# Second FFN up, rounds 3 to 10: the convolution's unit as a block product of seven half-token products

### What is the reference?

```python
h = rms_norm_2(x, ffn_norm_g[l]) * (1 + scale_f) + shift_f
u, v = jnp.split(h @ w_up[l], 2, axis=-1)
u = causal_depthwise_conv(u, conv_w[l], conv_b[l])
x = x + gate_f * ((jax.nn.silu(u) * v) @ w_down[l])
```

### Which lines change?

The u unit of a round is a matrix of 256 output columns by 512 tokens with a depth of 1024. In rounds 3 to 10 (r from R0 = 2 to R1 = 10, counted from zero) it is taken as a product of 2x2 blocks: weights in blocks of 128 columns by half the depth, tokens in blocks of half the depth by 256 tokens. Seven block products (in the form with shared sums) replace eight. Each has four 128x128 weight blocks, each with three matmuls of 256 tokens. Four of the seven take sums of token blocks (t_sum 0 to 3), which are made and split once, in rounds 1 and 2, by VectorE, GpSimd and ScalarE; two of them lie over xT, which goes to DRAM before and comes back after. Four of the seven take sums of weight blocks, which VectorE makes anew in each round, in place of the raw weights. ScalarE copies two products, and VectorE adds them into the blocks of the result in PSUM. The v tiles are as before, and the first of them is cut into parts that stand between the products. The loops are unrolled on all engines. The diff, cut to its core:

```diff
+R0, R1 = 2, FT // 2 - 1
+IN_ORDER = (1, 5, 6, 2, 7, 3, 4)
...
+def half_slot(r, j):
+    q = (7 * (r - R0) + IN_ORDER.index(j)) % 4
+    return q // 2, slice(q % 2 * 4, q % 2 * 4 + 4)
...
+        t_at = [(ada_at, ada_at + 4096), (x_at, x_at + 4096), (x_at + 8192, x_at + 12288),
+                (G0 + 4 * T * 2 * R1, G0 + 4 * T * (FT + 2 * R1))]
+        t_hi = [sb(f"t{n + 1}_hi", [P, 4, HALF], F32R, at=t_at[n][0])[:, :, :] for n in range(4)]
+        t_lo = [sb(f"t{n + 1}_lo", [P, 4, HALF], F32R, at=t_at[n][1])[:, :, :] for n in range(4)]
+        t_sum = [sb(f"t{n + 1}_sum", [P, 4, HALF], at=t_at[n][1])[:, :, :] for n in range(4)]
+        g_prod = sb("g_prod", [P, FT, T], at=G0 + 4 * FT * T)
+        w_sum = hn[:, 0, :].rearrange("p (k n) -> p k n", k=4)
+        five = [rstd[:, n * HALF:(n + 1) * HALF] for n in range(2)]
...
+        def w_of(r, j):
+            return {1: w_block(r, 0, 0), 2: w_block(r, 0, 1), 3: w_block(r, 0, 1), 4: w_block(r, 1, 1),
+                    5: w_sum, 6: w_block(r, 0, 0), 7: w_block(r, 1, 0)}[j]
...
+        one_at = psum[:, 4 * 512 + HALF:5 * 512]
+        c12_at = psum[:, 5 * 512:5 * 512 + HALF]
+        c21_at = psum[:, 6 * 512 + HALF:7 * 512]
+        c22_at = psum[:, 7 * 512:7 * 512 + HALF]
+        five_at = psum[:, 7 * 512 + HALF:8 * 512]
+        B11, B12, B21, B22 = [(slice(4 * kh, 4 * kh + 4), slice(th * HALF, th * HALF + HALF)) for kh in range(2) for th in range(2)]
...
-            with sp.Fori(0, FT // 2) as i:
-                for half in range(2):
-                    n = u0 + half
-                    sp.wait_ge(lo_done, i * 4 + (2 * n - 2))
-                    sp.dma_start(raw[n % 2][:, :].rearrange("p (k n) -> p k n", k=KD),
-                                 k_tiles(w, 0, KD, i * 256 + half * FFN)).then_inc(raw_in[n % 2], 16)
-            for n in range(S_DOWN2 // 2, S_END // 2):
+            for n in range(u0, u0 + 2):
+                unit(n)
+            sp.wait_ge(freed["dve"], FREED[S_OUT2 + KD - 1][1])
+            for half in range(2):
+                ks = slice(4 * half, 4 * half + 4)
+                sp.dma_start(x_kept[:, ks, :], xT[:, ks, :]).then_inc(x_saved, 16)
+            for n in range(u0 + 2, u0 + 2 * R0 + 2):
+                unit(n)
+            for r in range(R0, R1):
+                unit(u0 + 2 * r + 3)
+                unit(u0 + 2 * r + 2)
...
+            def product_lo(r, j):
+                w, ks = half_slot(r, j)
+                pool.wait_ge(hi_done, SPLIT_NO[r, j])
+                pool.tensor_tensor(w_lo[w][:, ks, :], w_of(r, j), w_hi[w][:, ks, :].bitcast(F32), ALU.subtract).then_inc(lo_done, 1)
...
+            def third_sum():
+                pool.wait_ge(half_lo, 3 * PIECES)
+                pool.wait_ge(x_saved, LANDED + 32)
+                out = t_sum[2]
+                pool.tensor_tensor(out, h_hi[:, B22[0], B22[1]].bitcast(F32), h_hi[:, B12[0], B12[1]].bitcast(F32),
+                                   ALU.subtract).then_inc(t3_summed, 1)
+                pool.wait_ge(t3_summed, ONCE + 1)
+                pool.tensor_tensor(out, out, h_lo[:, B22[0], B22[1]].bitcast(F32), ALU.add).then_inc(t3_summed, 1)
+                pool.wait_ge(t3_summed, ONCE + 2)
+                pool.tensor_tensor(out, out, h_lo[:, B12[0], B12[1]].bitcast(F32), ALU.subtract).then_inc(t3_summed, 1)
...
-            with pool.Fori(0, FT // 2 - 1) as i:
-                for j in range(4):
-                    lo(None, S_UP2 + j, i * 4 + (S_UP2 + j + 5))
-            for s in range(S_DOWN2, S_END):
-                lo(s)
+            for x in SPLITS[S_UP2 + 4:]:
+                if x == up_tile(R0 - 1, 1, 0):
+                    third_sum()
+                if x in range(S_END):
+                    lo(x)
+                else:
+                    product_lo(*x)
...
+            def copy_one(r):
+                after_product(act, r, 1)
+                act.wait_ge(freed["dve"], FREED[up_tile(r - 1, 0, 1)][1])
+                act.activation(c21_at, one_at, ACT.Copy).then_inc(one_copied, 1)
+            def copy_five(r):
+                after_product(act, r, 5)
+                if r > R0 + 1:
+                    act.wait_ge(c22_made, ONCE + r - R0 - 1)
+                act.activation(five[r % 2], five_at, ACT.Copy).then_inc(five_copied, 1)
...
-            ffn_dve(S_UP2, 1)
+            def w_add(r, j):
+                u = up_tile(r, 0, 0) // 2
+                before = ONCE + 4 * (r - R0)
+                if j == 5:
+                    dve.wait_ge(raw_in[u % 2], RAW_COUNT[u])
+                    if r > R0:
+                        dve.wait_ge(lo_done, SPLIT_NO[r - 1, 5])
+                    ins = dve.tensor_tensor(w_of(r, 5), w_block(r, 1, 0), w_block(r, 1, 1), ALU.add)
+                elif j == 7:
+                    dve.wait_ge(w_summed, before + 1)
+                    ins = dve.tensor_tensor(w_of(r, 7), w_block(r, 0, 0), w_block(r, 1, 0), ALU.subtract)
+                elif j == 6:
+                    dve.wait_ge(w_summed, before + 2)
+                    dve.wait_ge(lo_done, SPLIT_NO[r, 1])
+                    ins = dve.tensor_tensor(w_of(r, 6), w_of(r, 5), w_block(r, 0, 0), ALU.subtract)
+                else:
+                    dve.wait_ge(w_summed, before + 3)
+                    dve.wait_ge(lo_done, SPLIT_NO[r, 2])
+                    ins = dve.tensor_tensor(w_of(r, 3), w_block(r, 0, 1), w_of(r, 6), ALU.subtract)
+                ins.then_inc(w_summed, 1)
...
+            def first_t_sum():
+                t_add(0, hi_of(B12), hi_of(B11), ALU.subtract)
+                t_add(0, t_sum[0], lo_of(B12), ALU.add)
+                t_add(0, t_sum[0], lo_of(B11), ALU.subtract, True)
+            def second_t_sum():
+                dve.wait_ge(x_saved, LANDED + 32)
+                dve.wait_ge(t_summed, ONCE + 1)
+                t_add(1, hi_of(B22), t_sum[0], ALU.subtract)
+                t_add(1, t_sum[1], lo_of(B22), ALU.add, True)
+            def fourth_t_sum():
+                dve.wait_ge(t_summed, ONCE + 2)
+                t_add(3, hi_of(B21), t_sum[1], ALU.subtract)
+                t_add(3, t_sum[3], lo_of(B21), ALU.add, True)
+            def seed_c12(r):
+                after_product(dve, r, 6)
+                dve.wait_ge(five_copied, ONCE + r - R0 + 1)
+                dve.tensor_tensor(c12_at, c21_at, five[r % 2], ALU.add).then_inc(c12_seeded, 1)
+            def make_c22(r):
+                after_product(dve, r, 7)
+                dve.tensor_tensor(c22_at, c21_at, five[r % 2], ALU.add).then_inc(c22_made, 1)
...
+            dve.wait_ge(half_lo, 3 * PIECES)
+            for r in range(R0 - 1):
+                taps2(r, 0)
+                taps2(r, 1)
+                if r == R0 - 2:
+                    first_t_sum()
+                    second_t_sum()
+                gated_up(r, 0)
+                gated_up(r, 1)
+                if r == R0 - 2:
+                    t_part_lo(0)
+                g_low(r, 0)
+                g_low(r, 1)
+            r = R0 - 1
+            fourth_t_sum()
+            taps2(r, 0)
+            w_add(R0, 5)
+            w_add(R0, 7)
+            t_part_lo(1)
+            taps2(r, 1)
+            w_add(R0, 6)
+            gated_up(r, 0)
+            for r in range(R0, R1):
+                if r == R0:
+                    t_part_lo(2)
+                gated_up(r - 1, 1)
+                w_add(r, 3)
+                g_low(r - 1, 0)
+                g_low(r - 1, 1)
+                seed_c12(r)
+                if r == R0:
+                    t_part_lo(3)
+                make_c22(r)
+                if r + 1 < R1:
+                    w_add(r + 1, 5)
+                taps2(r, 0)
+                if r + 1 < R1:
+                    w_add(r + 1, 7)
+                    w_add(r + 1, 6)
+                taps2(r, 1)
+                gated_up(r, 0)
...
-            ffn_pe(S_UP2, 2)
+            first_round(S_UP2, 2)
+            for s in range(S_UP2 + 4, S_UP2 + 4 * R0):
+                if s == S_UP2 + 4 * R0 - 1:
+                    pe.wait_ge(lo_done, splits(s))
+                    pe.matmul(ps[5][:, 0:HALF], w_hi[s % 4][:, 0, :], h_hi[:, 0, 0:HALF], start=True, stop=True)
+                    pe.matmul(ps[6][:, HALF:T], w_hi[s % 4][:, 0, :], h_hi[:, 0, 0:HALF], start=True, stop=True)
+                tile(s, h_hi, h_lo)
+            def product(r, j):
+                w, ks = half_slot(r, j)
+                out = {1: one_at, 2: one_at, 3: c12_at, 4: c21_at, 5: five_at, 6: c21_at, 7: c21_at}[j]
+                if j in (5, 6, 7, 4):
+                    t = {5: 0, 6: 1, 7: 2, 4: 3}[j]
+                    x, xl = t_hi[t], t_lo[t]
+                    if r == R0:
+                        pe.wait_ge(t_low, ONCE + t + 1)
+                else:
+                    b = {1: B11, 2: B21, 3: B22}[j]
+                    x, xl = h_hi[:, b[0], b[1]], h_lo[:, b[0], b[1]]
+                pe.wait_ge(lo_done, SPLIT_NO[r, j])
+                if j == 1:
```

(242 more changed lines are left out.)

17 lines of the change are left out of this document (14 added, 3 removed).

### What does the profiler show before the change?

The page is one execution under the profiler, slowest core; times in us unless marked ns, Lnnn a source line. Parts: engine busy times, 40 slices in busy tenths (PEclk is TensorE's granted clock), DMA queues, the critical chain, the costliest instruction groups (busy, mean ns, idle before and its releaser), DMA issues.

```text
span 1350.1 us, 21809 instructions
## 1 busy us (share of the span) xinstructions
PE 1333.5 (99%) x8014; PEld 1125.5 (83%) x8014; DVE 802.3 (59%) x1626; ACT 618.4 (46%) x1064; POOL 619.3 (46%) x334
## 2 busy tenths in 40 slices
PE   8999999999999999999999998999999999999998
PEld 7878888888998888888889976788998888888887
DVE  5898875456778676767897968714652323221222
ACT  7237566464354545453223535675453434432222
POOL 7545232126364444444544479623354444444441
PEclk9999999999999999999999999999999999999999
DMA  7931121115535444445663232122132222233221
GB/s 218 228 99 47 49 63 49 32 35 171 169 109 160 150 152 146 145 130 164 210 196 122 78 94 65 33 63 63 64 124 93 93 93 93 94 99 104 86 86 63
DMA packets 188315, 146.22 MB, mean 108 GB/s; under 512 B 21561, under 2 KB 186659, under 8 KB 188240
## 3 DMA queue, kind: packets, MB, share of 16 engines
q1 hardware_dynamic: 186528, 144.59, 34.9%
q10 hardware_dynamic: 1200, 0.36, 0.1%
q0 software_dynamic: 512, 0.25, 0.1%
HBM read 143.08 MB, written 2.10 MB: 108 GB/s over the span
## 4 chain that ended last, share of the span: by engine, by line
PE 91%; POOL 4%; DVE 2%; issue 1%; ACT 1%; DMA 0%; DVEq 0%; POOLq 0%; ACTq 0%
PE ps L2283 27%; PE ps L2285 27%; PE ps L2284 27%; POOL w_lo L820 2%; PE ps L2477 2%; PE ps L2533 1%; PE ps L2562 1%; POOL hg L656 1%; PE ps L2762 1%; DVE qd L2077 1%; DVE hf L2085 1%; POOL kd_odd L652 0%; PE ps L2735 0%; PE ps L2367 0%; PE ps L2806 0%
## 5 line engine op out<-in xcount | busy, mean ns | idle before, releaser
L820 POOL TENSOR_TENSOR w_lo<-raw,w_hi 128x1024 fp32r<-128x1024 f32 (+2 forms) x224 | 518.5, 2318 | 666.5 <-ACT w_hi L920 401.6
L2283 PE MATMUL ps<-h_hi,w_hi 128*128 128x512 f32 (+1 forms) x1336 | 497.2, 372 | 0.0
L2284 PE MATMUL ps<-h_lo,w_hi 128*128 128x512 f32 (+1 forms) x1336 | 493.3, 369 | 0.0
L2285 PE MATMUL ps<-h_hi,w_lo 128*128 128x512 f32 (+1 forms) x1336 | 493.0, 369 | 0.0
L2283 PEld LDWEIGHTS ps<-h_hi,w_hi 128*128 128x128 f32 x1336 | 251.8, 188 | 46.0 <-issue 4.7
L2285 PEld LDWEIGHTS ps<-h_hi,w_lo 128*128 128x128 f32 x1336 | 251.8, 188 | 42.8
L2284 PEld LDWEIGHTS ps<-h_lo,w_hi 128*128 128x128 f32 x1336 | 251.9, 189 | 40.7
L920 ACT ACTIVATE w_hi<-raw 128x1024 fp32r<-128x1024 f32 (+2 forms) x136 | 133.5, 984 | 215.3 <-PE ps L2285 194.5
L1251 ACT ACTIVATE w_hi<-raw 128x1024 fp32r<-128x1024 f32 x88 | 93.3, 1060 | 211.8 <-PE ps L2285 211.8
L2283 PE MATMUL ps<-g_hi,w_hi 128*128 128x512 f32 (+1 forms) x394 | 144.9, 368 | 0.0
L2285 PE MATMUL ps<-g_hi,w_lo 128*128 128x512 f32 (+1 forms) x394 | 144.4, 366 | 0.0
(11 more groups left out here) (373 smaller groups left out, 1703.1 us busy)
## 6 DMA issues: line engine op xcount, KB each, us to landing
ada<-in_ada_w SPq DMA_DIRECT2D x48, 512.0 KB, 3.8
raw<-in_ffn_w_up SPq DMA_DIRECT2D x22, 1024.0 KB, 4.9
raw<-in_w_up SPq DMA_DIRECT2D x22, 1024.0 KB, 4.9
raw<-in_w_in SPq DMA_DIRECT2D x21, 1024.0 KB, 5.1
raw<-in_ffn_w_down SPq DMA_DIRECT2D x8, 896.0 KB, 5.9
raw<-in_w_down SPq DMA_DIRECT2D x8, 896.0 KB, 4.6
raw<-in_w_in SPq DMA_DIRECT2D x16, 256.0 KB, 3.7
raw<-in_w_out SPq DMA_DIRECT2D x4, 1024.0 KB, 5.2
```

What stands on the lines that cost most here:

```text
L820: pool.tensor_tensor(w_lo[slot % 4][:, 0:nk, :], part[:, :, slot % 2 * P:(slot % 2 + 1) * P], w_hi[slot % 4][:, 0:nk, :].bitcast(F32), ALU ...
L2283: pe.matmul(out_ap, w, x, start=first, stop=False, **kw)
L2284: pe.matmul(out_ap, w, xl, start=False, stop=False, **kw)
L2285: return pe.matmul(out_ap, wl, x, start=False, stop=last, **kw)
```

### How fast was the old version?

| what | value |
|---|---|
| median of 3 runs | 1354.9 us (1352.37 to 1357.09) |
| span of the profiled execution | 1350.1 us |
| TensorE busy | 1333.5 us, 99% |
| TensorE weight loads busy | 1125.5 us, 83% |
| VectorE busy | 802.3 us, 59% |
| ScalarE busy | 618.4 us, 46% |
| GpSimd busy | 619.3 us, 46% |
| granted TensorE clock | 9 (tenths of full speed, 9 is 90% or more) in all 40 slices |

### What was expected?

The prediction took TensorE to bound the kernel, with 91% of the chain that ended last. It summed 1354.9 us less 6.4 us of narrower matmuls plus 3.5 us of set-up waits to 1352.0 us, range 1347.0 to 1358.0.

### Faster or slower?

The kernel now needs 2.8% more time.

The changed kernel takes 1391.4 us (median of 4 runs, 1389.6 to 1392.9), the kernel before in the same comparison 1354.8 us (4 runs, 1352.4 to 1357.1). The ratio is 1.0276 with a 95% interval of 1.0258 to 1.0294: 36.6 us slower.

What follows compares the result with a forecast made beforehand.

Steps and rivals of the forecast that it cites:

- TensorE's saving: Eight block rounds: 84 narrow matmuls (10.08 us) replace 48 wide ones (10.88 us), saving 0.80 us a round, 6.4 us in all.
- Inside the eight rounds I expect no wait: Block rounds: ScalarE, VectorE and GpSimd get about 11 to 13 us of work each per 21 us round, so no wait.
- The set-up waits: The two rounds before the block rounds: TensorE waits for token and weight sums, about 3.5 us, within 0 to 11.
- The five passes on VectorE: Set-up: five VectorE passes of 1,024 elements take 10 to 14 us ahead of the product that frees a bank.
- The slower way that the prediction did name: Set-up: VectorE and GpSimd hold each other up, TensorE waits 14 us, time 1362 us; slower by over 0.3% had chance 0.14.

### Why was the prediction wrong?

The prediction was 1352.0 us with a range of 1347 to 1358; the time is 1391.4 us. The main cause of the measured outcome is that in the block rounds the u weights' single raw buffer can't be loaded again until the last of the seven operands that come out of it is split. This closes a loop of splits, load and weight sums that takes 25.7 us where TensorE needs 21. With the u weights of six of the eight block rounds loaded a round ahead into a third buffer, and no pass of an engine changed, the kernel took 1365.1 us, 26.3 us less, and those rounds took 21.04 us each.

Step by step:

- TensorE's saving, 0.80 us a round from 84 narrow matmuls at 120 ns for 48 wide ones at 227 ns: about right. Before, a round's 96 wide matmuls took 21.76 us; freed of the loop it took 21.04, so 0.72 us.
- "Inside the eight rounds I expect no wait": this step failed. It added up each engine's work for a round (11 to 13 us; the window of the changed kernel from 1085 to 1111 us shows 13.9 for VectorE, 11.1 for ScalarE, 15.3 for GpSimd) and found each below 21 us. But the raw buffer was the thing in use for too long. Before, a pair of weight tiles was released after two splits of 2.4 us, and TensorE never waited for its next load. After, seven operands hang on it: even with the old round's taps moved ahead of the new weights, its period, 24.8 us, was 13.5 us of splits (5.2 of them of v tiles, in order among the operands) with a weight sum and its high part between them, and a load of 7.9 us. No sum over one engine shows that.
- The load had no term in the prediction. In the changed kernel the loads of the u and the v weights are issued together and the one needed first stands behind the other: 8.15 us until it has landed, against 5.10 us when it goes first. With the order of the two loads swapped alone the kernel took 1375.0 us.
- The set-up waits, put at 3.5 us within 0 to 11: too small. TensorE waits 4.1 and 4.2 us there, and it runs at the low clock behind both. With the passes that add the tokens' low parts left out, the kernel with the third buffer became 11.0 us faster, and one with the old round's taps moved ahead 12.2 us. The five passes on VectorE were read as 10 to 14 us and took 15.3 (2.16 + 6.63 + 3.24 + 3.25).
- The clock was not in the sum. After six of the seven waits in the block rounds some steps ran at 1.2 GHz. In the block rounds this should add little to the time, since the chain of waits over a round holds no TensorE piece and a slow matmul only uses up what would have been waiting; that was not measured apart. In the set-up, where no loop stands behind it, it comes on top: in the kernel with the third buffer the waits there add 8.6 us and the slow steps 3.6 us, and with the passes left out 1.3 and 0.2 us are left, a difference of 10.7 us where the time fell by 11.0.
- The slower way that the prediction did name, 14 us of waiting in the set-up and 1362 us, is near what the set-up alone cost, 12 us with the clock. It says nothing of the block rounds, where the larger loss is.

The sum: 26.3 us for the six rounds, 11.0 us for the set-up and about 5.5 us of waits and slow steps that the kernel with both changes, the third buffer and the passes left out, still has, less 6.4 us of narrower matmuls, make 36.4 us of the 36.6 measured. The first two terms are differences of measured times, so only the last two, read from traces, are tested by it: 5.5 less 6.4 is -0.9 us, and that kernel measured 0.7 us below the kernel before of the first comparison (0.2 us above the one measured beside it). Even freed of both costs, the change gains nothing.

A second explanation fell only late: that VectorE and GpSimd were simply too full because they hold each other up. They do (a pass of 1,024 elements took 3.24 us instead of 1.21), and moving the old round's taps ahead of the new weights brought only 2.4 us, as it would have it. But the third buffer took no pass away and the period fell to TensorE's own. What holding each other up adds to the loop was not measured by itself. An estimate from the chain of the changed kernel: two weight sums took 1.75 and 2.72 us there where one takes 0.69 us alone, and two splits 3.18 us instead of 2.53, together 3.7 us of a loop of 26.0. Without them it would still last 22.3 us, longer than TensorE's 21.

### What carries over to other kernels?

When operands are derived in place from a loaded buffer, count how long the buffer is held and add the load: if the buffer is the only one of its kind and the sum is longer than a round, that is the period, however idle each engine is. The chain of waits shows such a loop as a piece of DMA behind the last reader of the buffer, coming back at a fixed distance. A gain of a few per cent in the bound engine's work (here 6.4 us) is worth having only if the work it hands to the others is hidden in the set-up too.

### What did the runs show of the hardware?

A VectorE pass with two inputs from SBUF took 1.21 us for 1,024 elements with GpSimd idle, and 3.24 us with GpSimd splitting or summing at the same time. VectorE and then GpSimd, in the changed kernel's timeline:

```profile
1009.85 3.24 DVE L2496 TENSOR_TENSOR t_sum<-h_hi,t_sum 128x1024 f32<-128x1024 f32 x1
...
1016.29 1.27 DVE L2487 TENSOR_TENSOR g_prod<-ps,sq 128x512 f32<-128x512 f32 x2
...
1021.90 1.21 DVE L2496 TENSOR_TENSOR t_sum<-h_hi,t_sum 128x1024 f32<-128x1024 f32 x1
```

```profile
1008.74 3.26 POOL L935 TENSOR_TENSOR t_sum<-t_sum,h_lo 128x1024 f32<-128x1024 f32 x1
```

Passes that read one input from PSUM did not slow down: the two gated products at 1016.29 took 1.27 us for both, though GpSimd was at work. GpSimd's passes grew as well: two splits of 1,024 elements took 6.65 us from 1011.96, against 2.40 us for one undisturbed. The Trainium skill, "SBUF — State Buffer", section "SBUF: two separate sides", calls the port pair of the two engines an exclusive lock that the one who comes later waits out, for VectorE when it has two SBUF inputs and GpSimd reads SBUF; the trace agrees: 3.24 against 1.21 us for a pass with two SBUF inputs, and no growth for the gated products with one.

The granted clock fell after TensorE had stood still for some microseconds and came back within the round: 0.50 after the wait of 4.0 us, 1.00 after that of 1.2 us.
